# Delta rule: 16x16 diagonal blocks inverted by forward substitution on VectorE, by way of DRAM

### What is the reference?

```python
G = jnp.cumsum(g, axis=-1)
decay = jnp.exp(jnp.where(causal, G[..., :, None] - G[..., None, :], -jnp.inf))
kk = jnp.einsum('bnhid,bnhjd->bnhij', k, k)
a_mat = jnp.where(strict, beta[..., :, None] * kk * decay, 0.0) + jnp.eye(chunk)
rhs = jnp.concatenate([beta[..., None] * v, (beta * gam)[..., None] * k], axis=-1)
sol = lax.linalg.triangular_solve(a_mat, rhs, left_side=True, lower=True)
```

### What was edited?

The 16x16 diagonal blocks of the matrix (8 heads x 8 blocks = 64) are packed to 128 rows of 16 columns per head, stored to DRAM in 64-byte rows, loaded with one block on each of 64 partitions, and inverted there by 15 steps of forward substitution (two VectorE operations each). The inverse and its transpose are stored, loaded back in rows of 64 bytes, and spread into block diagonal matrices. A prompt tile then does only levels 4 to 6 on TensorE, the stream tile none. The gate matmuls that stood at the removed levels are one run of 156. VectorE's loop over the prompt tiles is unrolled.

```diff
# TensorE
-                gates(30)
                 w(dd["at"], tot(2, 2))
-                for g in range(2):
-                    w(dd["atl"], tot(2 * lev, g + 1))
-                    for h in range(4 * g, 4 * g + 4):
-                        m = pe.transpose(ps[1][:, h * P:(h + 1) * P], atl[:, h, :], ident)
-                    m.then_inc(dd["x"], 1)
-                gates(24)
-                for l in range(1, lev):
+                gates(156)
+                if streams:
+                    w(dd["vb"], tot(1, 1))
+                for l in range(0 if streams else LEVELS - TOP):
+                    if l:
+                        for g in range(2):
+                            w(dd["t"], tot(PER_T, 2 * l + g + 1))
+                            for h in range(4 * g, 4 * g + 4):
+                                m = pe.transpose(ps[3][:, h * P:(h + 1) * P], tb[:, h, :], ident)
+                            m.then_inc(dd["tx"], 1)
                     for g in range(2):
...
                         for h in range(4 * g, 4 * g + 4):
                             m = pe.matmul(ps[1][:, h * P:(h + 1) * P], atl[:, h, :], tb[:, h, :], start=True, stop=True)
                         m.then_inc(dd["x"], 1)
...
                     gates(14)
...
                     gates(20)
# ScalarE
+                def tri_out():
+                    w(dd["packed"], tot(1, 1))
+                    act.dma_start(tri_dram.rearrange("h p c -> p h c"), packed).then_inc(tri_st, 16)
+                def tri_in():
+                    w(dd["at"], tot(2, 2))
+                    w(tri_st, tot(16, 16))
+                    act.dma_start(TRI.rearrange("p r c -> p (r c)"), tri_dram.rearrange("h (b r) c -> (h b) (r c)", b=NB)).then_inc(tri_ld, 16)
+                def inv_out():
+                    w(dd["solved"], tot(1, 1))
+                    act.dma_start(inv_dram.rearrange("(a h) (b r) c -> (h b) a (r c)", a=2, b=NB), SOLVE[0:H * NB, 0:2, :]).then_inc(inv_st, 16)
+                def inv_in():
+                    w(inv_st, tot(16, 16))
+                    act.dma_start(spread_in[streams], inv_dram[H if streams else 0:, :, :].rearrange("g p c -> p g c")).then_inc(inv_ld, 16)
...
                     hi(4)
+                    tri_out()
+                    tri_in()
                     s(1, 0)
                     s(1, 1)
-                    xc(1)
                     hi(5)
-                    xc(2)
+                    inv_out()
+                    inv_in()
                     hi(6)
                     s(2, 0)
-                    xc(3)
+                    xc(0)
# VectorE
                 v.tensor_tensor(atb, atb, ps8(1), ALU.mult).then_inc(dd["at"], 1)
+                w(dd["at"], tot(2, 1))
+                lk(v.tensor_tensor(xb, atb, bm(cst[:, BLK_S, :]), ALU.mult))
+                v.tensor_reduce(packed, xb.rearrange("p h (b c) -> p h c b", b=NB), X, ALU.add).then_inc(dd["packed"], 1)
                 w(dd["qk"], tot(1, 1))
                 v.tensor_tensor(qkd, eb, ps8(3), ALU.mult).then_inc(dd["at"], 1)
...
+                w(tri_ld, tot(16, 16))
+                for j in range(NT - 1):
+                    n, m = NT - 1 - j, j + 1
+                    rows, known = TSOL[:, j + 1:, 0:m], TSOL[:, j:j + 1, 0:m]
+                    part = TSUB[:, j + 1:, 0:m]
+                    lk(v.tensor_tensor(part, TRI[:, j, j + 1:].unsqueeze(2).to_broadcast([H * NB, n, m]), known.to_broadcast([H * NB, n, m]), ALU.mult))
+                    lk(v.tensor_tensor(rows, rows, part, ALU.subtract))
+                v.tensor_copy(TSOLT, TSOL.rearrange("p r c -> p c r")).then_inc(dd["solved"], 1)
+                w(inv_ld, tot(16, 16))
+                def blocks(mat, side, g):
+                    src = spread_in[streams][:, side * H + 4 * g:side * H + 4 * g + 4, :]
+                    return v.tensor_tensor(mat[:, 4 * g:4 * g + 4, :].rearrange("p h (b c) -> p h b c", b=NB), src.unsqueeze(2).to_broadcast([P, 4, NB, NT]),
+                                           cst[:, BLK_S, :].rearrange("p (b c) -> p b c", b=NB).unsqueeze(1).to_broadcast([P, 4, NB, NT]), ALU.mult)
```

More of the change, by code:

```diff
@@ L98, in build @@
             ("gates_T", (2 * KD, P, T)), ("qkv_dram", (3, P, H * T)), ("conv_dram", (P, NC * T)),
-            ("x1_spill", (P, TILES * D)), ("xg_spill", (P, GT, D)), ("gates_dram", (CHUNKS, P, TD // GTOK, ET * GTOK)))}
-        gates_T, qkv_dram, conv_dram, x1_spill, xg_spill, gates_dram = (
-            dram[n] for n in ("gates_T", "qkv_dram", "conv_dram", "x1_spill", "xg_spill", "gates_dram"))
+            ("x1_spill", (P, TILES * D)), ("xg_spill", (P, GT, D)), ("gates_dram", (CHUNKS, P, TD // GTOK, ET * GTOK)),
+            ("tri_dram", (H, P, NT)), ("inv_dram", (2 * H, P, NT)))}
+        gates_T, qkv_dram, conv_dram, x1_spill, xg_spill, gates_dram, tri_dram, inv_dram = (
+            dram[n] for n in ("gates_T", "qkv_dram", "conv_dram", "x1_spill", "xg_spill", "gates_dram", "tri_dram", "inv_dram"))
         first_sems = []
@@ L287, in build @@
             "tx", "t", "tt", "ktr", "kd", "ks", "r2", "dl", "dlc", "o2", "sup", "snew", "oroot", "oscaled",
-            "otr", "out", "vtr", "vb", "ksH", "ksc", "oss", "dm", "grow", "init")}
+            "otr", "out", "vtr", "vb", "ksH", "ksc", "oss", "dm", "grow", "init", "packed", "solved")}
+        tri_st, tri_ld, inv_st, inv_ld = (sem(n) for n in ("tri_st", "tri_ld", "inv_st", "inv_ld"))
+        SOLVE = at(SLOT[3], 4, NT * NT)
+        TSOL, TSOLT, TRI, TSUB = (SOLVE[0:H * NB, i, :].rearrange("p (r c) -> p r c", c=NT) for i in range(4))
+        packed = at(SLOT[6], H, NT)
+        spread_in = {False: at(SLOT[3] + 2 * NT * NT, 2 * H, NT), True: at(SLOT[3] + 2 * NT * NT, H, NT)}
+        TOP = 4
+        PER_ATL, PER_X, PER_TX, PER_T, PER_TT = 6, 6, 10, 6, 8
         dd_link_d = sem("dd_link_d")
@@ L301, in count_s @@
         def count_s(per, k):
-            prompt = {2 * 4: 2 * LEVELS, 2 * 4 - 2: 2 * LEVELS - 2, 4 * 4 - 6: 4 * LEVELS - 6}.get(per, per)
-            return PT * prompt + k
+            return PT * per + k
         @block.sync
@@ L407, in _ @@
             next_raw(N0 + 7)
-            sp.wait_ge(dd["tx"], count_s(10, 10))
+            sp.wait_ge(dd["tt"], count_s(PER_TT, 2))
             state_1(1)
@@ L568, in delta @@
                 blk = cst[:, BLK_S, :] if streams else ones
-                lev = 4 if streams else LEVELS
                 def out_rows():
@@ L608, in delta @@
                 m.then_inc(dd["vtr"], 1)
-                gates(30)
                 w(dd["at"], tot(2, 2))
-                for g in range(2):
-                    w(dd["atl"], tot(2 * lev, g + 1))
-                    for h in range(4 * g, 4 * g + 4):
-                        m = pe.transpose(ps[1][:, h * P:(h + 1) * P], atl[:, h, :], ident)
-                    m.then_inc(dd["x"], 1)
-                gates(24)
-                for l in range(1, lev):
+                gates(156)
[8 more added lines that the diff above has]
+                            m.then_inc(dd["tx"], 1)
                     for g in range(2):
-                        w(dd["atl"], tot(2 * lev, 2 * l + g + 1))
-                        w(dd["t"], tot(2 * lev - 2, 2 * l - 1 + g))
+                        w(dd["atl"], tot(PER_ATL, 2 * l + g + 1))
+                        w(dd["t"], tot(PER_T, 2 * l + g + 1))
                         for h in range(4 * g, 4 * g + 4):
@@ L624, in delta @@
                         m.then_inc(dd["x"], 1)
[L625 to L629, removed]
                     gates(14)
                     for g in range(2):
[L632 to L635, removed]
+                        w(dd["xc"], tot(PER_X, 2 * l + g + 1))
+                        w(dd["tt"], tot(PER_TT, 2 * l + g + 1))
+                        for h in range(4 * g, 4 * g + 4):
+                            if l < 2:
                                 m = pe.matmul(ps[2][:, h * P:(h + 1) * P], ttb[:, h, :], xb[:, h, :], start=True, stop=True)
-                        else:
-                            for h in range(4 * g, 4 * g + 4):
+                            else:
                                 m = pe.matmul(ps[3][:, h * P:(h + 1) * P], xb[:, h, :], ttb[:, h, :], start=True, stop=True)
@@ L641, in delta @@
                     gates(20)
-                w(dd["t"], tot(2 * lev - 2, 2 * lev - 2))
+                w(dd["t"], tot(PER_T, 0 if streams else PER_T))
                 for h in range(H):
@@ L648, in delta @@
                 gates(24)
-                w(dd["tt"], tot(2 * lev, 2 * lev))
+                w(dd["tt"], tot(PER_TT, 2 if streams else PER_TT))
                 if not streams:
@@ L979, in xc @@
                     for g in range(2):
-                        w(dd["x"], tot(2 * lev, 2 * l + g + 1))
-                        if l > 1:
-                            w(dd["tx"], tot(4 * lev - 6, 4 * l - 6))
+                        w(dd["x"], tot(PER_X, 2 * l + g + 1))
+                        if l:
+                            w(dd["tx"], tot(PER_TX, 4 * l - 2))
```

(54 more changed lines are left out.)

### Where does the old version spend its time?

How to read it: one execution, slowest core, us unless ns; L and a number is a source line. 1 busy time by engine, 2 the same in 40 slices (tenths; PEclk the granted TensorE clock), 3 DMA queues, 4 the chain that set the end, 5 groups by cost and what they waited for, 6 DMA issues and landing times. The chain is left out here.

```text
span 4507.4 us, 66879 instructions
## 1 busy us (share of the span) xinstructions
PE 4388.0 (97%) x25933; PEld 4099.5 (91%) x25933; DVE 3413.2 (76%) x4218; ACT 1339.8 (30%) x1776; POOL 1429.0 (32%) x872
## 2 busy tenths in 40 slices
PE   8999999999999999999888999999999999999997
PEld 8999999999998998999887999989989999999985
DVE  5798995334333331168978999999999999999998
ACT  4323233222222211232372222222222222222222
POOL 0111123222222333233443343333343343343332
PEclk8999999999999999999999999999999999999998
DMA  3223233221234333221289999999999999999998
GB/s 123 84 84 91 83 92 114 77 76 62 81 104 172 122 126 145 103 103 66 102 282 364 389 391 395 394 371 386 395 389 393 393 391 392 394 392 392 391 383 338
DMA packets 255164, 1084.69 MB, mean 241 GB/s; under 512 B 23600, under 2 KB 72112, under 8 KB 181424
## 3 DMA queue, kind: packets, MB, share of 16 engines
q0 software_dynamic: 74752, 538.99, 30.5%
q1 hardware_dynamic: 139824, 399.73, 25.1%
q10 hardware_dynamic: 40320, 142.10, 8.1%
HBM read 1015.85 MB, written 64.88 MB: 240 GB/s over the span
## 5 line engine op out<-in xcount | busy, mean ns | idle before, releaser
L488 PE MATMUL ps<-xhi,hi 128*128 128x320 f32 x2560 | 769.2, 314 | 4.1 <-ACT arena L836 4.1
L488 PE MATMUL ps<-xlo,hi 128*128 128x320 f32 x2560 | 758.1, 309 | 0.0
L2638 PE MATMUL ps<-xlo,whi 128*128 128x384 f32 x1984 | 665.7, 336 | 0.0
L2638 PE MATMUL ps<-xhi,whi 128*128 128x384 f32 x1984 | 664.5, 335 | 0.0
L3073 POOL DMA_INDIRECT work<-in_peer_u,sel x256 | 429.5, 1678 | 649.7 <-DVE hid L2963 624.3
L2674 PE MATMUL ps<-vhi,ahi 128*128 128x512 f32 x1488 | 588.6, 396 | 25.5 <-DVE workr L2941 25.1
L3073 POOL DMA_INDIRECT work<-in_peer_v,sel x256 | 395.6, 1545 | 673.6 <-DVE keep L2983 666.3
L2983 DVE SCALAR_TENSOR_TENSOR keep<-work,act_w,keep 128x2048 f32<-128x2048 f32 x256 | 601.3, 2349 | 8.0 <-DMA work<-in_peer_v,sel 7.4
L2963 DVE CUSTOM_DVE_ANT_0 work<-work,keep 128x2048 f32<-128x2048 f32 x256 | 585.1, 2287 | 23.8 <-DMA work<-in_peer_u,sel 22.8
L2675 PE MATMUL ps<-workr,ahi 128*128 128x512 f32 x1488 | 588.4, 395 | 0.0
L2676 PE MATMUL ps<-vhi,alo 128*128 128x512 f32 x1308 | 516.6, 395 | 0.0
(11 more groups left out here) (373 smaller groups left out, 7821.3 us busy)
## 6 DMA issues: line engine op xcount, KB each, us to landing
work<-in_v_units ACTq DMA_DIRECT2D x256, 512.0 KB, 7.8
keep<-in_w_first SPq DMA_DIRECT2D x160, 512.0 KB, 3.6
work<-in_u_units SPq DMA_DIRECT2D x120, 512.0 KB, 7.9
wraw<-in_u_units SPq DMA_DIRECT2D x120, 512.0 KB, 7.3
keep<-in_w_units SPq DMA_DIRECT2D x32, 1024.0 KB, 4.9
gates_dram<-work SPq DMA_DIRECT2D x8, 3072.0 KB, 12.1
gbuf<-gates_dram SPq DMA_DIRECT2D x30, 768.0 KB, 10.6
arena<-in_w_units SPq DMA_DIRECT2D x32, 512.0 KB, 3.9
```

Of the source, the lines that this page charges most:

```text
L488: m = pe.matmul(out[:, o:o + HT], w[:, k, :], x[:, 8 * kh + k, c], start=kh == 0 and i == 0, stop=kh == 1 and i == 23)
L2638: pe.matmul(out, h3[:, k, :], (xlo if m % 2 else xhi)[:, 8 * half + k, :], start=half == 0 and m == 0, stop=False)
```

### How long did it take before?

| What | Before |
|---|---|
| median of 3 runs | 4507.73 us (4507.19 to 4511.1) |
| span of the profiled execution (which has no other time of its own) | 4507.4 us |
| TensorE matmul busy, whole span | 4388.0 us, 97% |
| VectorE / ScalarE busy | 3413.2 us (76%) / 1339.8 us (30%) |
| TensorE busy from 940 to 1070 us (prompt tiles) | 129.64 us of 130 |
| the same stretch, VectorE / ScalarE / DMA share | 50.23 us / 34.05 us / 0.25 |
| TensorE busy from 1330 to 1460 us (end of the stream tile and after) | 122.36 us of 130 |
| granted TensorE clock from 780 to 1330 us | 1.00 |

### Did it help?

Run time went down by 1.1%.

| What | Before | After |
|---|---|---|
| median time | 4508.85 us (4 runs, 4507.19 to 4511.1) | 4456.44 us (4 runs, 4455.92 to 4464.37) |
| ratio | 1 | 0.989, interval 0.9878 to 0.9902 |
| profiled execution: time and span | 4507.4 us span | 4456.63 us, span 4455.0 us |
| from the first product of the first delta tile to the first of the output products | 765.2 to 1459.9, 694.7 us | 766.9 to 1408.7, 641.8 us |
| of it, the four prompt tiles | 517.4 us, 129.35 each | 470.7 us, 117.7 each |

What follows compares the result with a forecast made beforehand. TensorE was taken as the limit in the delta rule: 70 us removed, each prompt tile keeping some 5.5 us after 8.5 idle (four 22), the stream tile 9, so 31 us less: 4477 us, range 4455 to 4504.

Steps and rivals of the forecast that it cites:

- the stream tile: Last delta rule tile: loses all 48 products and 24 transposes, 13.3 us, gives about 4 to waits, keeps 9.
- the fill: Run of 156 gate matmuls on TensorE in each tile, about 0.147 us each, 23 us, while the inverse blocks come serially.
- TensorE as the limit: In the delta rule TensorE is busy all but a third of a microsecond in 130; work leaving it shortens the kernel.
- the second product with the decay matrix: Ahead of the gate matmuls: two more VectorE operations of 1.22 us before the second half delay TensorE about 1 us.
- The price of the removed work: Levels 0 to 3 on TensorE: 14.2 us a prompt tile, 13.3 us in the stream tile, together 70 us.
- the length of the serial chain: Packing, store, load, 30 operations, store, load: first store after ScalarE's order at 1183, last load 1209, first block product 1210.
- the 7 us of idle time forecast at the end of the fill: Prompt tile: TensorE idles about 7 us between the gate matmuls' end, near 1204, and the first block product, 1210.
- The store in 64-byte pieces: First transfer of the chain, packed blocks to DRAM: 4.7 us, taken from a store in 120-byte pieces.
- The load of 2,048 such pieces: Last transfer of the chain, bringing the inverses back in small pieces: 5 to 6 us.
- The two other transfers: Load of the blocks before the substitution, about 2.5 us, and store of the inverses after it, 2.5 us.
- The 30 dependent operations: VectorE's substitution between the block load and the inverse store: 0.32 us and a little more each, 11 us.
- The feared way to the other side: Four transfers queue behind 512 KB weight loads, take twice as long; tile idles 20 us or more, kernel near 4525 us.

### Why the kernel got faster, and what the forecast missed

**The main cause.** Levels 0 to 3 of the inversion left TensorE, which in the prompt tiles was busy in all but a third of a microsecond in 130. That work is worth 73.1 us of the stretch of the delta rule: so much shorter it was when the substitution was left out and TensorE's first wait stood behind the fill, so that no wait of TensorE remained. The changed kernel pays 20.2 us of it back, 14.1 in idle time of TensorE and 6.1 in longer busy time, and keeps 52.9; the measured time fell by 52.4 us, from 4508.85 to 4456.44. With products of the same number and size put back, unused, the stretch grew by 68.7 us and the kernel took 4528.27 us.

The forecast was 4477 us, within 4455 to 4504, by a gain of 31 us. TensorE as the limit and the price of what left it are as the runs show, but the time lies only 1.4 us inside the range: a prompt tile kept 11.7 us and not 5.5. Two smaller misses went the other way (the second product with the decay matrix and the stream tile, below), so the error in the chain is larger than the total shows.

**The price of the removed work** was forecast as 14.2 us a prompt tile and 13.3 us for the stream tile, 70 in all, from the pace of one level's products and transposes. It measured 14.8 and 13.8 us, 73.1 in all, so this step was right. Of the 0.6 us more in a prompt tile, 0.36 is TensorE's one wait in the tile before, for ScalarE's copy in level 3, which went with that level. The rest is probably the slower first gate matmul behind each switch (0.23 us against 0.15 us from one start to the next), which was not counted.

**The step that failed is the length of the serial chain**, and with it the 7 us of idle time forecast at the end of the fill in each prompt tile. There the trace shows about 0.3 us at each of two places. From the first store's issue to the landing of the inverses the forecast had 26 us; it took 19.7. The issue itself came 2 us after the start of the fill, as forecast, and the first product 1.9 us after the landing instead of 1.

- The store in 64-byte pieces was forecast at 4.7 us, by a store in 120-byte pieces of another stage; it took 2.2. The load of 2,048 such pieces was forecast at 5 to 6 us and took 3.0. The two other transfers, forecast at 2.5 us, took 2.1 and 2.4. All four took 9.7 us and not some 15. The error was to take one slow row as the price of small pieces; behind the 2.5 and the 5 to 6 us stood no row at all. The Trainium skill, on the page "DMA: Bandwidth & Descriptors", section "Anatomy of one DMA — SWDGE (gpsimd) path", has a fixed part of about 2.0 us and a variable part of bytes over 436 GB/s, which makes an estimate of 2.15 us for 64 KB and 2.3 for 128 KB. Here three of the four transfers agree within 0.1 us, though they go by ScalarE's queue, and the fourth is 0.7 us longer.
- The 30 dependent operations were forecast at 0.32 us and a little more each, 11 us; each starts 0.21 to 0.25 us after the one before, and all took 9.2 us, of which 2.2 are a single held operation (below), and the copy of the transpose 0.4 more.
- A part of the miss is in the adding up. By the forecast's own times the first product, at 1210, is 6 us behind the end of the fill, at 1204, and with the 1 us ahead of the fill a tile loses 7 us; the sum used 8.5. With 7 it would have come to 38 us and not 31.

**The second product with the decay matrix** was forecast to come 1 us late for TensorE; it came 2.06 us late, since the packing took 2.45 + 1.88 us and not twice 1.22. In the stream tile, where the first packing operation took 1.23 us, TensorE waited 0.52. This wait, and not the chain's end, is the largest loss in a prompt tile. With the wait moved behind the fill the four tiles took 464.1 us instead of 470.7, and the kernel 4442.44 us, of which 7.1 us lie in the stretch of the delta rule and are put down to the move: no less work, only a wait put where its data is needed. The chain started earlier with the fill, since its first store stands behind a weight preparation that waits for the tenth gate matmul of the fill; the expectation that the time would come back as idle at the end was wrong.

**The stream tile** was forecast to lose 4 us to waits, 9 us left of 13. It lost 7.6 and kept 6.2. ScalarE stood in its wait for the store of the inverses while TensorE needed a gate evacuation from it, which left TensorE idle for 4.13 us, 0.52 came ahead of the fill, and behind the long wait the granted clock was at half, which made the same matmuls take 3.0 us longer. Stretches of the changed kernel (start and end, length, busy time of TensorE, its weight loads, VectorE, ScalarE and GpSimd with instruction counts, granted clock, DMA share, GB/s):

```profile
1255.00:1275.00 20.00, 19.63 (x132) 19.36 (x132) 12.09 (x35) 2.98 (x4) 5.62 (x3) 1.00 0.42 129
1275.00:1279.00 4.00, 0.00 (x0) 0.00 (x0) 0.51 (x2) 0.48 (x2) 0.00 (x0) 0.86 0.16 33
1279.00:1283.00 4.00, 3.90 (x15) 3.93 (x16) 2.72 (x2) 1.23 (x2) 2.70 (x1) 0.50 0.38 98
1283.00:1287.00 4.00, 4.00 (x26) 3.99 (x26) 1.46 (x2) 0.00 (x0) 0.19 (x1) 0.79 0.67 229
```

With the two evacuations moved ahead of the store, the stretch was 3.5 us shorter and the kernel took 4447.0 us; the 4.13 us were gone, and 1.79 us of idle stood at the chain's end instead. ScalarE's place in the chain had been named in the forecast for the prompt tiles; for the stream tile no cost of the clock was.

**The feared way to the other side** was that the four transfers queue behind the weight loads and take twice as long. They did not, as the 9.7 us show. But that a longer chain would cost so much was right: with the substitution done twice, 7.6 us more of chain, each prompt tile took 9.5 us longer and the kernel 4498.99 us, 0.2% under the kernel before. The gain hangs on the fill of 23 us covering the chain, nearly to the microsecond.

**The unrolled loop**, changed alone in the kernel before, gave 4509.36 us and the same tiles: no part.

### What carries over to other kernels?

Where an engine is busy without a gap, price the work that leaves it at full rate and then look only at whether the new chain fits behind what the engine has left to do; here a chain of 19.7 us, issued 2 us into a fill of 23 us and with 1.9 us more to the first product, just fitted, and 7.6 us more cost 45.4 of 52.9 us. Price each transfer by a measured row of the same direction, size and surroundings, give a lone slow row a range, and follow every in-order queue that stands in the chain, since whoever waits in it (here ScalarE) holds up work that has nothing to do with the chain. Put a wait where its data is first used: the 2 us ahead of a fill that did not need them were the largest loss left in each prompt tile.

### What did the runs show of the hardware?

Some VectorE operations of the chain take 2 us longer than their neighbours of the same shape, and each such one in the tile shown runs into a GpSimd operation. GpSimd's timeline in one prompt tile of the changed kernel:

```profile
1023.29 2.40 POOL L1496 TENSOR_TENSOR lo<-keep,hi 128x1024 fp32r<-128x1024 f32 x1 [11.83 <-ACT hi L738]
...
1040.24 2.42 POOL L1496 TENSOR_TENSOR lo<-keep,hi 128x1024 fp32r<-128x1024 f32 x1 [4.88 <-ACT hi L738]
1050.37 2.41 POOL L1496 TENSOR_TENSOR lo<-keep,hi 128x1024 fp32r<-128x1024 f32 x1 [7.71 <-ACT hi L738]
```

The substitution step that started at 1040.27 took 2.45 us where the one before it took 0.22, and it ended at 1042.72, when GpSimd's ended (1042.66). The packing product that started at 1024.32 took 2.45 us: 1.37 until 1025.69, when GpSimd's ended, and 1.08 more. In the stream tile no GpSimd operation runs beside the packing product, and it takes 1.23:

```profile
1250.91 1.23 DVE L1345 TENSOR_TENSOR keep<-arena,cst 128x1024 f32<-128x1024 f32 x1
```

The four spreading products took 3.54 us together, from 1051.60, with GpSimd busy until 1052.78. That is 1.2 + 2.2 + about 0.8 us of held time in one tile. When TensorE's wait was moved behind the fill, GpSimd's operations fell beside others of VectorE, and now those were long. A 128x8 operation (L1354) takes 0.16 us in every tile of the changed kernel; in the kernel with the wait moved it took 2.03 in the tile shown, and ended when GpSimd's did, at 1027.2. The changed kernel's line stands first:

```profile
L1354 DVE TENSOR_TENSOR smalld<-smalld x5: 154/156/157, 792.6 to 1256.5; 128x8 f32<-128x8 f32 x5
...
1025.19 2.03 DVE L1354 TENSOR_TENSOR smalld<-smalld 128x8 f32<-128x8 f32 x1
...
1024.78 2.41 POOL L1496 TENSOR_TENSOR lo<-keep,hi 128x1024 fp32r<-128x1024 f32 x1 [4.93 <-ACT hi L738]
```

In the stream tile of the changed kernel it also went the other way: a GpSimd operation that started 0.02 us behind a spreading product of 0.69 us took 2.89 us instead of 2.4, and the next spreading product 2.85. The Trainium skill, on the page "SBUF — State Buffer", section "SBUF: two separate sides", says that a VectorE operation with two SBUF inputs and a GpSimd operation that reads SBUF take a shared pair of ports as an exclusive lock for the whole instruction, so that the later one blocks until the other is done. These rows agree with it within 0.2 us. No run took the GpSimd operations away, so that this is the cause was read from the times, and no run was made to test it. Two of the three held places of a prompt tile lie in the chain behind its first store and would be the first place to look for room in it; the third, the packing product, stands ahead of the operation for which TensorE waits 2.06 us.

The granted clock of TensorE fell to half (0.50, the 1.2 GHz level) behind an idle of 4.13 us in the stream tile, and gate matmuls then started 0.27 us apart instead of 0.147; behind the idles of 2.06 us in the prompt tiles it stayed at 1.00, and with ScalarE's two gate evacuations moved ahead of the store of the inverses it was 0.73 in the 4 us with an idle of 1.79 us. So the length of the last idle alone does not tell whether it falls.
